# Layer two's memory unit moved into layer one's last norm, conditioning products moved ahead of the transposes, branches turned around

## The edit

In the score loop `partial_sums` moves from the end of the step to behind the scores, ahead of the transposes of the probabilities, for all but the last of its tiles. Layer two's memory unit (the product of `mem` with `w_mem_kv[1]`) moves from layer two's projections to the end of layer one: its first two products stand ahead of the transposes of the normed rows, the other five behind them, its weights come first in layer two's tile order, and its token sums are made ahead of layer one's experts; its results get buffers of their own. The normed rows are transposed into four banks in place of two. The branch is turned around: the usual case (no further round) follows the test directly, the rounds stand in the else part behind it, and TensorE loads the number at the fourth expert pair. The context is loaded late in layer one, and transposed behind its router product, in place of the start. A constant matrix is left out, its factor put into the variance.

```diff
-UNIT_AT = ((6, 9, 11, 12, 27, 30, 32), (4, 9, 11, 12, 27, 30, 32))
+UNIT_AT = ((6, 9, 11, 12, 27, 30, 32), (6, 11, 13, 0, 27, 30, 32))
...
+LN2_BANKS = ((7, 6), (4, 5))
+LOAD_PAIR = 3
...
-        raw = {"x": xres, "mem": view(2048, TC, D), "ctx_2": view(4096, TC, D)}
+        raw = {"x": xres, "mem": view(2048, TC, D), "ctx_2": view(14848, TC, D)}
...
-        ccT = kmT = view(7168, CC, T)
+        ccT = view(7168, CC, T)
+        kmT = [view(7168, CC, T), memT[:, 0:CC, :]]
...
             for l in range(DEPTH):
+                if l:
+                    for c in (0, 1):
+                        tile(block_of("w_mem_kv", l * 2 + c))
...
-                for c in (0, 1):
-                    tile(block_of("w_mem_kv", l * 2 + c))
+                if l == 0:
+                    for c in (0, 1):
+                        tile(block_of("w_mem_kv", l * 2 + c))
...
+                    if pr == LOAD_PAIR:
+                        pe.wait_ge(s_rounds, C.next("rounds"))
+                        settle(pe)
+                        more = pe.value_load(rounds_i[0:1, 0:1])
...
                     scatter(PAIRS - 1)
                     pe.wait_ge(*last.pop(0))
-                    all_read()
-
-                return last_scatter
+
+                return more, last_scatter
...
-            for n in ("mem", "ctx_2"):
-                turned_input(n, "act")
+            turned_input("mem", "act")
+
+            def turned_keys(tc):
+                pe.wait_ge(s_keys, C.next("keys"))
+                transposes([key_rows[:, tc, h * P:h * P + P] for h in range(MEM_HEADS)], ring_bank("act"), "act")
+
+            def memory_unit(l, summed, between=None):
+                unit(memT, mem_sums[l], summed=summed, between=between, last_but_one=lambda: turned_keys(0))
 
...
                 tile_features(X, T, "dve", fresh=(l > 0))
+                if l:
+                    turned_keys(1)
...
-                unit(cbT, conv_sums, summed=ROWS_SUMMED * l + 2, kh=CC // 2)
...
-                unit(memT, mem_sums, summed=ROWS_SUMMED * l + 3, last_but_one=lambda: turned_keys(0))
+                unit(cbT, conv_sums, summed=ROWS_SUMMED * l + 2 + l, kh=CC // 2)
+                if l == 0:
+                    memory_unit(l, 3)
                 tile_features(X, T, "act")
-                turned_keys(1)
+                if l == 0:
+                    turned_keys(1)
...
                     if summed:
                         fold(summed)
                         summed = None
+                    if s in ADA_STEPS[:-1]:
+                        partial_sums(ADA_STEPS.index(s))
                     if 0 <= s - 2 < len(UNITS1):
                         what, h, n = UNITS1[s - 2]
                         pe.wait_ge(s_probs, C.next("probs"))
...
-                    if s in ADA_STEPS:
-                        partial_sums(ADA_STEPS.index(s))
-                        if s == ADA_STEPS[-1]:
-                            summed = last[0]
+                    if s == ADA_STEPS[-1]:
+                        partial_sums(ADA_TILES - 1)
+                        summed = last[0]
...
-                if l == DEPTH - 1:
+                if l == 0:
+                    pe.wait_ge(s_ctx_loaded, 16)
+                    turned_input("ctx_2", "act")
...
-                last_scatter = expert_pairs()
-
-                pe.wait_ge(s_rounds, C.next("rounds"))
-                settle(pe)
-                more = pe.value_load(rounds_i[0:1, 0:1])
+                more, last_scatter = expert_pairs()
+
                 begun = (dict(C.k), dict(last), unsent[0])
-                with pe.If(more >= 1):
+                with pe.If(more < 1):
                     last_scatter()
+                    pe.sem_inc(o_used, PAIRS * N_OVER)
+                held = dict(last)
+                with pe.Else():
+                    C.k, unsent[0] = dict(begun[0]), begun[2]
+                    last.clear()
+                    last.update(begun[1])
+                    last_scatter()
+                    all_read()
                     with C.loop(pe, N_OVER, "round") as rd:
                         selections()
                         with C.loop(pe, PAIRS, "over pair") as pr:
                             pe.wait_ge(o_loaded, ((l * N_OVER + rd) * PAIRS + pr) * 96 + 96)
                             expert_pair(pr, lambda i: i, lambda n: None)
                             pe.drain().then_inc(o_used, 1)
-                ended = dict(C.k)
-                with pe.Else():
-                    C.k, unsent[0] = dict(begun[0]), begun[2]
-                    last.clear()
-                    last.update(begun[1])
-                    last_scatter()
-                    C.k = ended
-                    pe.sem_inc(o_used, PAIRS * N_OVER)
-                    pe.sem_inc(s_full["act"], OVER_INC["full_act"] * N_OVER)
-                    pe.sem_inc(s_full["dve"], OVER_INC["full_dve"] * N_OVER)
-                all_read()
+                last.clear()
+                last.update(held)
+                settle(pe)
+
+                def normed_rows_turned():
+                    for tc in range(TC):
+                        turned_rows(acc, tc, LN2_BANKS[tc])
+
                 if l == DEPTH - 1:
                     pe.wait_ge(s_ctx, 1)
                     context_chunk(0)
-                for tc in range(TC):
-                    turned_rows(acc, tc)
-            for n in range(1, 4):
+                    context_chunk(2)
+                    normed_rows_turned()
+                else:
+                    memory_unit(l + 1, 1 + ROWS_SUMMED * (l + 1), normed_rows_turned)
+            for n in (1, 3):
                 context_chunk(n)
...
-                with act.If(more >= 1):
+                with act.If(more < 1):
+                    act.drain().then_inc(s_sig, PAIRS * N_OVER)
+                    act.sem_inc(s_read["act"], OVER_INC["read_act"] * N_OVER)
+                    act.sem_inc(s_full["act"], OVER_INC["full_act"] * N_OVER)
+                with act.Else():
                     with C.loop(act, N_OVER, "round"):
                         selections()
                         with C.loop(act, PAIRS, "over pair") as pr:
                             expert_pair(pr)
-                with act.Else():
-                    act.drain().then_inc(s_sig, PAIRS * N_OVER)
-                    act.sem_inc(s_read["act"], OVER_INC["read_act"] * N_OVER)
                 table_of(ACT.Sqrt)
+                if l < DEPTH - 1:
+                    first_product()
                 row_norm(acc, 0, TC)
                 for tc in range(TC):
-                    turned_rows(2, l, tc)
+                    turned_rows(2, l, tc, LN2_BANKS[tc][1])
 
...
+                if l < DEPTH - 1:
+                    memory_summed(l + 1)
                 expert_pairs()
                 more = dve.value_load(rounds_i[0:1, 0:1])
                 begun = dict(C.k)
-                with dve.If(more >= 1):
+                with dve.If(more < 1):
+                    accumulate(row_stats)
+                    drain().then_inc(s_read["dve"], OVER_INC["read_dve"] * N_OVER)
+                    dve.sem_inc(s_gate_read, PAIRS * N_OVER)
+                    dve.sem_inc(s_select, N_OVER)
+                    dve.sem_inc(s_full["dve"], OVER_INC["full_dve"] * N_OVER)
+                with dve.Else():
+                    C.k = dict(begun)
                     accumulate()
                     with C.loop(dve, N_OVER, "round"):
                         tsc(flat(position), flat(position), float(-SLOTS), None, ALU.add)
...
                             expert_pair()
                     for i in range(2 * TC):
                         row_stats(acc, i // 2, i % 2)
-                ended = dict(C.k)
-                with dve.Else():
-                    C.k = dict(begun)
-                    accumulate(row_stats)
-                    C.k = ended
-                    drain().then_inc(s_read["dve"], OVER_INC["read_dve"] * N_OVER)
-                    dve.sem_inc(s_gate_read, PAIRS * N_OVER)
-                    dve.sem_inc(s_select, N_OVER)
                 row_norm(acc, 0, TC)
+                if l < DEPTH - 1:
+                    filled()
                 for tc in range(TC):
-                    turned_rows(2, l, tc)
+                    turned_rows(2, l, tc, LN2_BANKS[tc][0])
                 C.next("norm", 2 * DC)
+                if l < DEPTH - 1:
+                    memory_unit(l + 1, second_filled=True)
 
             dve.wait_ge(s_tables2, 64)
 
```

More of the change, by code:

```diff
@@ L123, in build @@
         s_x = sem("x_loaded")
-        s_inputs = sem("mem_and_context_loaded")
+        s_inputs = sem("mem_loaded")
+        s_ctx_loaded = sem("context_loaded")
         s_turns = sem("positions_and_frequencies_loaded")
@@ L236, in build @@
         rounds_i = sb("rounds_i", [1, 1], I32)
-        wsums = sb("wsums", [P, 3 * FK2 * P])
+        wsums = sb("wsums", [P, 2 * TC * D])
+        vmem = sb("vmem", [P, TC, CONV])
```

(73 more changed lines are left out.)

26 lines of the change are left out of this document (13 added, 13 removed).

## What the kernel has to compute

```python
for l in range(DEPTH):                       # DEPTH = 2
    proj = x @ w_in[l]
    q, k, v, cb, cc, cu, qm, gates = jnp.split(proj, IN_SPLITS, axis=-1)
    ...
    kv = mem @ w_mem_kv[l]                   # the memory unit: depends on mem only
    y_mem = attention(qm, kv[:, :512], kv[:, 512:])
    y_attn = diff_attention(q, k, v, ...)
    y_conv = short_gated_conv(cb, cc, cu, conv_w[l])
    merged = g0 * (y_attn @ w_br_attn[l]) + g1 * (y_conv @ w_br_conv[l]) + g2 * (y_mem @ w_br_mem[l])
    x = layer_norm(ALPHA * x + merged @ w_out[l], ln1_g[l], ln1_b[l])
    f = grouped_moe(x, w_router, router_bias, w_exp_gate[l], w_exp_up[l], w_exp_down[l])
    x = layer_norm(ALPHA * x + f, ln2_g[l], ln2_b[l])
# second block: silu(c) @ w_ada[l] + b_ada[l], silu(c_ctx) @ w_ada[l] + b_ada[l]; ctx is its second input
```

## Where the time went without the edit

| what | value |
| --- | --- |
| median of three runs | 2352.96 us |
| the profiled execution, own time | 2345.36 us |
| its span in the profile | 2343.6 us |
| mean granted TensorE clock | 0.984 |
| TensorE matmul busy | 2232.1 us, 95% |
| VectorE busy | 1186.9 us, 51% |
| ScalarE busy | 451.3 us, 19% |
| read from HBM | 448.73 MB, 192 GB/s over the span |

### One profiled run, no edit

The page is one execution under the profiler, slowest core; times in us unless marked ns, Lnnn a source line. Parts: engine busy times, 40 slices in busy tenths (PEclk is TensorE's granted clock), DMA queues, the critical chain, the costliest instruction groups (busy, mean ns, idle before and its releaser), DMA issues.

```text
span 2343.6 us, 24658 instructions
## 1 busy us (share of the span) xinstructions
PE 2232.1 (95%) x9725; PEld 1396.9 (60%) x9725; DVE 1186.9 (51%) x1984; ACT 451.3 (19%) x1013; POOL 3.5 (0%) x23
## 2 busy tenths in 40 slices
PE   8999899999989998999999898899999999998998
PEld 6755445444466754445444585678888888554453
DVE  2755675211166356762111338775566423686765
ACT  2002402211111014122111215420000102352010
POOL 0000000000000000000000000000000000000000
PEclk9999999999999999999999999999999999999999
DMA  8345834699953459336999611001212123403340
GB/s 351 144 169 231 354 125 170 278 424 427 427 228 128 160 206 390 158 144 249 424 427 427 263 72 37 1 1 72 108 72 76 60 99 143 165 26 143 135 170 18
DMA packets 35983, 451.41 MB, mean 193 GB/s; under 512 B 5160, under 2 KB 7066, under 8 KB 8474
## 3 DMA queue, kind: packets, MB, share of 16 engines
q1 hardware_dynamic: 33264, 448.67, 47.4%
q10 hardware_dynamic: 2602, 1.12, 0.2%
HBM read 448.73 MB, written 1.05 MB: 192 GB/s over the span
## 4 chain that ended last, share of the span: by engine, by line
PE 77%; DMA 10%; DVE 8%; DVEq 2%; issue 1%; ACT 1%; ACTq 1%; SPq 0%
PE banks L549 74%; DMA ring<-in_w_exp_up 10%; PE banks L1524 1%; DVE tiny L2976 1%; DVEq L2053 1%; PE banks L700 1%; DVE arena L2052 1%; PE banks L1064 0%; DVE arena L2041 0%; DVE arena L2993 0%; DVE ring L2078 0%; DVE tiny L2324 0%; DVE arena L2338 0%; DVE banks L2321 0%; PE banks L739 0%
## 5 line engine op out<-in xcount | busy, mean ns | idle before, releaser
L549 PE MATMUL banks<-ring,arena 128*64 128x512 f32 (+2 forms) x3322 | 979.9, 554 | 19.7 <-DMA ring<-in_w_exp_up 6.2
L549 PEld LDWEIGHTS banks<-ring,arena 128*128 128x128 f32 (+1 forms) x3322 | 451.6, 166 | 516.6 <-issue 482.6
L549 PE MATMUL banks<-arena 128*128 128x128 f32 (+6 forms) x1648 | 257.7, 348 | 17.1 <-ACT arena L2006 6.9
L549 PE MATMUL banks<-X,ring 128*128 128x256 f32 x1024 | 224.1, 381 | 2.8 <-DMA ring<-in_w_in 1.2
L549 PEld LDWEIGHTS banks<-arena 128*128 128x128 f32 (+2 forms) x1648 | 169.2, 180 | 89.8 <-issue 40.6
L549 PEld LDWEIGHTS banks<-X,ring 128*128 128x128 f32 x1024 | 194.9, 191 | 32.4 <-issue 2.8
L549 PE MATMUL banks<-arena,ring 128*128 128x256 f32 (+1 forms) x736 | 178.0, 398 | 2.4 <-ACT arena L1835 2.3
L549 PEld LDWEIGHTS banks<-arena,ring 128*128 128x128 f32 x736 | 139.3, 190 | 36.6 <-issue 17.3
L2176 DVE TENSOR_TENSOR arena<-arena,banks 128x512 f32<-128x512 f32 x16 | 11.0, 688 | 263.3 <-ACT arena L1672 263.3
L549 PE MATMUL banks<-ring 128*128 128x256 f32 x616 | 137.0, 379 | 0.0
L2078 DVE TENSOR_TENSOR ring<-ring 128x2048 f32<-128x2048 f32 (+1 forms) x56 | 119.7, 2138 | 18.0 <-ACT arena L1634 12.4
(11 more groups left out here) (346 smaller groups left out, 1888.7 us busy)
## 6 DMA issues: line engine op xcount, KB each, us to landing
ring<-in_w_in SPq DMA_DIRECT2D x38, 2048.0 KB, 9.8
ring<-in_w_exp_gate SPq DMA_DIRECT2D x32, 2048.0 KB, 13.5
ring<-in_w_exp_up SPq DMA_DIRECT2D x32, 2048.0 KB, 16.6
ring<-in_w_exp_down SPq DMA_DIRECT2D x32, 2048.0 KB, 11.8
ring<-in_w_ada SPq DMA_DIRECT2D x24, 2048.0 KB, 9.8
ring<-in_w_ffn SPq DMA_DIRECT2D x22, 2048.0 KB, 7.7
ring<-in_w_out SPq DMA_DIRECT2D x8, 2048.0 KB, 13.0
ring<-in_w_down SPq DMA_DIRECT2D x8, 1408.0 KB, 6.6
```

What stands on the lines that cost most here:

```text
L549: ins = nc.tensor.matmul(out, weights, moving, start=start, stop=stop)
```

## Timing with the edit

Faster: a run takes 1.3% less time than it did.

The changed kernel took 2320.12 us (median of four runs, 2317.47 to 2323.2) against 2353.09 us before (2352.8 to 2354.8): ratio 0.9873, 95% interval 0.9853 to 0.9894. The prediction was 2337 us, range 2329 to 2346; the gain was twice the forecast 16 us, and the time lies outside the range.

The account below looks back on a forecast made before the run. The prediction took VectorE to become the score stage's limit in place of TensorE. Its terms, 10 + 2.4 + 1.5 + 2.5, made about 16 us off 2353: 2337 us, range 2329 to 2346.

Parts of the forecast that it names:

- The score loop: Score stage: conditioning products ahead of the transposes cover TensorE's wait until VectorE limits; 5 us saved a layer, 10 in all.
- The weight stream: Score stage, in the slower case: the stream of weights sets the pace there, so the stage's gain is lost.
- The end of layer two: Layer two's share of two savings: 1.3 us from four banks for normed rows, 0.8 us from turning the test on rounds.
- the four banks: Transposes of the normed rows: four banks for two remove VectorE's 1.27 us wait between halves; 2.5 us for both layers.
- The start and the router: Context transposes leave the start, saving 2.4 us, and fit into TensorE's 3.0 us idle time at layer one's router.
- The branch: Layer ends: about 1.6 of TensorE's 2.4 us loss could go, less jumps on VectorE and ScalarE; 1.5 us for both layers.
- The memory unit: Layer one's end: two products fill TensorE's 4.5 us gap, but last products wait for weight sums; counted as zero.
- The slower outcome: Weight sums and VectorE jumps delay layer two's first projections some 10 us, score gain lost: 2359 us; chance of slower 0.03.

## Afterwards

### Why the gain was twice what was predicted

The main cause of the measured outcome is the order within the score loop, as the prediction had it: conditioning products that need nothing from the softmax now stand ahead of the transposes that wait for it. With that order alone the kernel before became 14.6 us faster, and taken out of the changed kernel it cost 11.3 us in the medians and 13.8 us in the spans. The direction was right; several sizes, and two of the mechanisms, were not. The terms of the forecast add up to 16.4 us, and the two traces differ by 26.6 us. Of the 10.2 us between them 3.1 lie in the score stages, 4.8 at the end of layer two, and 2.1 around layer one's router.

**The score loop (forecast 10 us).** The step that failed was that VectorE, and not TensorE, would become the limit, because it had only 0.72 us of idle time in a pair of steps. That was its longest single wait. VectorE was busy for 4.05 us of a pair's 5.21, so it was idle for 1.16 us, some of it in small pieces between its instructions. A pair went from 5.21 to 4.31 us, 0.90 us less and not 0.65. TensorE is now busy for 4.2 to 4.3 us of it, so TensorE is the limit, and VectorE keeps about 0.45 us of idle time. Over a whole stage TensorE is busy 52.3 of 54.1 us. Its waits for probabilities fell from 13.9 to 2.1 us, and the two stages got 7.5 and 5.6 us shorter, 13.1 us in all. The weight stream, named as the way to a slower kernel, moves 414 GB/s in them and yet holds nothing up: TensorE's waits show none for the conditioning tiles. In layer one 1.4 us of that is clock: TensorE's busy time there went from 53.7 us at a mean granted clock of 0.97 to 52.3 us at 1.00.

**The end of layer two (forecast 1.3 us for the four banks, 0.8 for the branch).** It became 6.9 us shorter. The four banks gave what was forecast: from the first transpose of the normed rows to the next product it is 1.75 us instead of 3.19. The test on the number of rounds gave 1.6 us, and the scatter behind it 1.0 us more, since it ran at full clock instead of a mean of 0.68; in layer one the scatter of the kernel before ran at full clock behind the same wait. The largest part, 2.65 us, came from a line that the prediction passed over and put at nothing: the usual path no longer waits for all banks to be read before the context products. The prediction passed over the second context product there as well. With this wait put back, and one context product in place of two, the kernel took 2323.94 us, 3.8 us more, and the stretch was 4.6 us longer: 2.63 us of wait, and 1.8 us because the product behind it ran partly at half clock. What the second product alone gives was not run. An estimate from the changed kernel's trace: with one product TensorE would have come to the transposes at 1296.4 us, and the rows of the norm were not there before 1297.7, so it covers about 1.3 us that dropping the wait alone would have left idle. This end of layer two is the largest missing term of the sum.

**The start and the router (forecast 2.4 us, and nothing at the router).** The context's transposes leave the start for layer one's router. From 45.93 to 48.24 us is 2.3 us and not 2.4; the start gave 2.5 us. That the transposes fit into TensorE's 3 us of waiting at layer one's router was right, but they did not merely fit: the stretch got 2.1 us shorter. With the context back at the start the kernel took 2325.72 us, 5.6 us more, and in its trace the stretch around the router was 3.4 us longer, at a mean granted clock of 0.82 instead of 0.92. Of eight traces the three without these transposes took 45.3, 45.6 and 46.5 us there; four of the five with them 42.9 to 43.2 us, and the fifth, the one with the memory unit put back, whose products there are the same, 46.4 us. So the filled wait went with a faster clock in four of five traces and does not assure it. The Trainium skill (TensorE: Matmul & The Clock Gate, Part 1) says that the default state is throttled and that activity releases the throttle. The traces agree in the main: the mean clock was 0.92 in four of those with the wait filled and 0.82 to 0.85 in the three without, but 0.85 in the fifth with it filled.

**The branch (forecast 1.5 us for both layers).** The usual case was put directly behind the test, and a jump over the unused rounds came to stand at its end. The test became 1.6 to 1.7 us cheaper in each layer, but in layer one TensorE stood idle for 5.14 us behind its last scatter and then ran its first products at half clock. With TensorE's branch alone turned back, both were gone and the kernel took 2310.79 us, 9.3 us faster than the changed one. In the traces it is 7.8 us: 5.1 us between layer one's last pair and layer two's scores, and 2.4 us around layer two's router, where the granted clock was 0.96 instead of 0.89. The second part is of the size by which that stretch varies among kernels that are equal there, and is not shown to come from the branch. So in layer one the jump over the unused rounds costs more than the cheaper test gives. In layer two the turning itself may have given nothing: the test took 0.73 us there with the branch turned back as well, with the number still loaded early. The prediction had counted the cost of the jump on VectorE, where the idle time ahead of the norm grew by 0.7 us in layer one and 0.3 in layer two, and put it at nothing on TensorE. The Trainium skill (Runtime: NRT & Kernel Launch, Instruction fetch mechanics) says that a taken branch to a target outside the loaded instructions must wait for a fetch by DMA. The trace fits that and does not prove it: one 0.02 MB packet of instructions moved within the 5.14 us, while the weight stream held the DMA engines full at 423 GB/s, but packets of that size also moved while TensorE worked on. Why the same jump shows no gap in layer two was not tried and stays open.

**The memory unit (forecast zero).** This is layer two's product of the memory rows, moved into the wait for layer one's last norm. The net was zero: with it put back the kernel took 2319.38 us, the same. But the reason given, that its last products would wait for their weight sums, failed. They waited 0.30 us, since a product takes 3.5 us and covers a sum of 2.4. So the forecast of zero came true by luck. The gain was given back to the idle 5.14 us and to the half clock: with the unit in its old place TensorE waits 5.54 us for the norm there, and its trace shows no idle time of the jump beside that. With TensorE's branch turned back and the unit moved, the stretch from the last pair to layer two's scores is 220.84 us; with the unit in its old place and the branch as changed it is 225.75 us. That the unit is worth about this 4.9 us once the jump is gone is argued from the two; the branch turned back with the unit in its old place was not run beside the other parts of the change.

**The slower outcome.** Its two losses, 10 us at layer two's first projections and the score stages' 10 us, would make about 2357 us from 2337, and not 2359. Neither came.

**What remains.** The medians differ by 33 us, the traces by 26.6; against the kernel before in the two later sets (2349.8 and 2350.3 us) it would be 30 us. Layer two's router (+1.3 us) is within the 43.7 to 47.4 us by which this stretch varies between kernels that are equal there. The expert pairs differ by -1.0 and +0.4 us. The four banks alone, the early load of the number alone and the constant matrix that was left out were not run.

### What to carry to other kernels

Where two engines hand work back and forth in a pipeline, put the products that need neither between the request and the wait; the longest wait of the other engine is no bound on the gain, so compare each engine's busy time in a step with the step's length, and the larger busy time is the nearest limit. Read a branch at both ends: the usual case that follows the test directly has a jump over the rest at its end, and that can be dear when TensorE's next work is on the path. Count every dropped wait and every product moved into a gap on its own, by its duration in the trace.

### What the runs showed of the hardware

The same kernel's executions differ, and TensorE's granted clock goes with it. In one set of runs of the kernel before, the spans went from 2344.6 us at a mean clock of 0.983 to 2353.4 us at 0.979. The stretch around layer two's router took 43.7 to 47.4 us in traces of kernels whose work there is the same, at clocks of 0.96 down to 0.86. A difference of 3 us between two single traces is therefore nothing by itself here.

The same jump can stand ahead of no idle time or of 5.4 us. In all four kernels that have both the jump behind the usual path and the moved unit, TensorE was idle for 5.14 to 5.44 us at layer one's end. At layer two's end three of them showed no gap, and the fourth, which waits for all banks to be read there, 2.63 us of wait for VectorE. The test with the usual case in the else part cost 2.31 us in layer one and 0.73 us in layer two of the same execution.

A short idle time of TensorE may or may not be followed by half clock. Behind the 2.63 us wait at layer two's end, with the wait for all banks put back, a product took 5.38 us and the granted clock fell to 0.50; behind the 2.65 us wait at the same place in the kernel before a product took 3.69 us, at a granted clock of 1.00.
